# The final RMSNorm of the last expert: all twelve row tiles loaded in expert 15, behind the scatter of expert 14, and moved by the sync queue

**Profiler page.** The page is one execution under the profiler, slowest core; times in us unless marked ns, Lnnn a source line. Parts: engine busy times, 40 slices in busy tenths (PEclk is TensorE's granted clock), DMA queues, the critical chain, the costliest instruction groups (busy, mean ns, idle before and its releaser), DMA issues. The chain is left out here.

```text
span 2151.0 us, 32511 instructions
## 1 busy us (share of the span) xinstructions
PE 1948.6 (91%) x12036; PEld 1738.0 (81%) x12036; DVE 1447.0 (67%) x2115; ACT 1084.8 (50%) x1603; POOL 571.6 (27%) x435
## 2 busy tenths in 40 slices
PE   6998897998888989988887599999999999999993
PEld 5887676787778978765776599999999999999993
DVE  2124944997762348979644677777777877787775
ACT  4233325887572143237632355555555565565573
POOL 2434335330853014354520111101100111111232
PEclk9999998999997999988888699999999999999997
DMA  5223222000003142220024477777777777777885
GB/s 189 92 90 122 79 78 79 1 1 1 17 25 127 60 186 98 75 102 1 16 94 157 137 240 242 244 248 249 253 259 246 244 261 259 245 248 262 284 291 192
DMA packets 55881, 327.78 MB, mean 152 GB/s; under 512 B 6576, under 2 KB 6704, under 8 KB 25200
## 3 DMA queue, kind: packets, MB, share of 16 engines
q1 hardware_dynamic: 34704, 251.33, 32.4%
q0 software_dynamic: 21088, 75.25, 11.4%
HBM read 291.16 MB, written 35.39 MB: 152 GB/s over the span
## 5 line engine op out<-in xcount | busy, mean ns | idle before, releaser
L1944 PE MATMUL psum<-xT,whi 128*128 128x384 f32 x1024 | 295.0, 360 | 1.4 <-DVE xT L1470 1.4
L1944 PE MATMUL psum<-xT,whi_x 128*128 128x384 f32 x1024 | 293.8, 359 | 0.0
L1612 PE MATMUL psum<-ht_hi,whi 128*128 128x512 f32 (+1 forms) x648 | 257.9, 398 | 19.7 <-DVE ht_lo L1079 11.4
L1496 DVE TENSOR_TENSOR wlo_x<-wraw_x,whi_x 128x2048 fp32r<-128x2048 f32 x96 | 218.3, 2286 | 57.6 <-ACT whi_x L993 57.6
L1945 PE MATMUL psum<-xT,wlo 128*128 128x192 f32 x1024 | 257.0, 251 | 0.0
L1945 PE MATMUL psum<-xT,wlo_x 128*128 128x192 f32 x1024 | 256.4, 250 | 0.0
L429 POOL TENSOR_TENSOR wlo<-wraw,whi 128x2048 fp32r<-128x2048 f32 x39 | 183.6, 4708 | 249.5 <-ACT whi L671 249.5
L1614 PE MATMUL psum<-ht_hi,wlo 128*128 128x512 f32 (+1 forms) x648 | 246.1, 380 | 0.0
L1613 PE MATMUL psum<-ht_lo,whi 128*128 128x512 f32 (+1 forms) x648 | 246.1, 380 | 0.0
L1496 DVE TENSOR_TENSOR wlo<-wraw,whi 128x2048 fp32r<-128x2048 f32 x94 | 213.3, 2283 | 20.9 <-ACT whi L993 20.9
L1945 PEld LDWEIGHTS psum<-xT,wlo 128*128 128x128 f32 x1024 | 196.5, 192 | 0.6
(11 more groups left out here) (344 smaller groups left out, 4528.7 us busy)
## 6 DMA issues: line engine op xcount, KB each, us to landing
wraw<-moe_chunks SPq DMA_DIRECT2D x96, 1024.0 KB, 4.9
wraw_x<-moe_chunks SPq DMA_DIRECT2D x96, 1024.0 KB, 6.0
wraw<-w_in_chunks SPq DMA_DIRECT2D x39, 1024.0 KB, 4.9
wraw<-w_out_chunks SPq DMA_DIRECT2D x8, 1024.0 KB, 6.5
xin<-x POOLq DMA_DIRECT2D x12, 512.0 KB, 5.1
x<-x POOLq DMA_DIRECT2D x6, 1024.0 KB, 7.1
acc_scratch<-x POOLq DMA_DIRECT2D x12, 512.0 KB, 2.9
h_scratch<-h POOLq DMA_DIRECT2D x12, 512.0 KB, 3.7
```

Of the source, the lines that this page charges most:

```text
L1496: tt(moe_lo[i % 4], moe_raw[i % 4].rearrange("p (k n) -> p k n", k=KT), moe_hi[i % 4].bitcast(F32), ALU.subtract).then_inc(w_lo_done, 1)
L1612: mm(out, wh, xh, start=first, stop=False, **kw)
L1944: mm(bank[:, 0:2 * TOK], hi[:, k, cols], xT[:, k, :], start=(k == 0), stop=False)
```

**Old kernel.**

| | before |
|---|---|
| time, median of 3 runs | 2152.39 us (2152.35 to 2153.03) |
| the profiled execution: its time, its span | 2152.78 us, 2151.0 us |
| TensorE busy | 1948.6 us, 91% |
| VectorE busy | 1447.0 us, 67% |
| ScalarE busy | 1084.8 us, 50% |
| GpSimd busy | 571.6 us, 27% |
| last matmul starts at | 2124.12 us |
| last store of rows issued at | 2137.96 us |

**Reference program.**

```python
h = rmsnorm(x, norm2_g[l])
x = x + expert_choice_ffn(h, w_router[l], w_gate[l], w_up[l], w_down[l])   # 16 experts
return rmsnorm(x, final_g)

# in expert_choice_ffn: each expert takes its cap tokens with the highest gates
xe = xf[idx]
hid = silu(xe @ w_gate[e]) * (xe @ w_up[e])
ye = (hid @ w_down[e]) * gate
out = zeros.at[idx].add(ye)
```

**Patch.** Tiles 0 to 11 are all loaded in expert 15, after the scatter of expert 14, on the sync queue that also brings the weights: tile 0 behind chunk 9, tile 1 behind chunk 10, tiles 2 and 3 behind chunk 11, the others after chunks 8 and 9 have been split. The stores of tiles move to the same queue. The rows of expert 14 are no longer gathered, normalized and stored a second time. The squares and the norms of the tiles move to steps `j` = 7, 8 and 9 of expert 15 in groups of four; norms 0 to 3 stand after the split of chunk 11 and norms 4 to 11 between the two down halves of the rows of expert 15. Expert 14 runs in the loop.

The diff, cut to its core:

```diff
-        fix_s = at("fix_s", S0 + 16, [P, D])
-        fix_p = at("fix_p", S0 + 20, [64, D])
+        fin2 = at("fin2", S0 + 16, [P, 2, D])
...
-            if t < 7:
-                return fin[:, t, :]
-            return moe_raw[(t - 7) // 2][:, D * ((t - 7) % 2):D * ((t - 7) % 2 + 1)]
+            if t < 9:
+                return fin[:, t, :] if t < 7 else fin2[:, t - 7, :]
+            return moe_raw[(t - 9) // 2][:, D * ((t - 9) % 2):D * ((t - 9) % 2 + 1)]
+        norm_order = ((0, 1, 2, 3), (4, 5, 6, 7), (14, 15, 8, 9, 10, 11), (16, 17))
+        def squared(n):
+            order = [i for group in norm_order for i in group]
+            return order.index(n) + 1
...
+            def load_final(t):
+                if t >= 6:
+                    sp.wait_ge(fss, squared(t - 6))
+                sp.dma_start(final_tile(t), acc_dram[t * P:(t + 1) * P, :]).then_inc(y_in[t % 6], 16)
+            def store_final(t):
+                sp.wait_ge(fy, t + 1)
+                sp.dma_start(y[t * P:(t + 1) * P, :], final_tile(t)).then_inc(y_out, 16)
             with sp.Fori(0, NE - 1) as e:
                 for j in range(ECH):
                     load_moe(e, j)
+            last = NE - 1
             for j in range(ECH - 4):
-                sp.wait_ge(w_lo_done, (NE - 1) * ECH + MOE_CHUNK + j + 1)
-                sp.dma_start(moe_raw[j % 4], w_moe[(NE - 1) * ECH + moe_src[j + 4]]).then_inc(moe_raw_in[j % 4][0], 16)
+                chunk_split(sp, last, j)
+                sp.dma_start(moe_raw[j % 4], w_moe[last * ECH + moe_src[j + 4]]).then_inc(moe_raw_in[j % 4][0], 16)
+                if j == 5:
+                    sp.wait_ge(scattered, last + 1)
+                for t in {5: (0,), 6: (1,), 7: (2, 3)}.get(j, ()):
+                    load_final(t)
+            for j in (8, 9):
+                chunk_split(sp, last, j)
+                for t in ((4, 5, 6), (7, 8, 9, 10, 11))[j - 8]:
+                    load_final(t)
+            for t in range(NT):
+                store_final(t)
...
-            def load_final(t):
-                if t >= 6:
-                    pool.wait_ge(fss, t - 5 + (2 if t >= 13 else 0))
-                pool.dma_start(final_tile(t), acc_dram[t * P:(t + 1) * P, :]).then_inc(y_in[t % 6], 16)
-            def store_final(t):
-                pool.wait_ge(fy, t + 1)
-                if t >= 6:
-                    pool.wait_ge(y_out[t % 6], 16)
-                pool.dma_start(y[t * P:(t + 1) * P, :], final_tile(t)).then_inc(y_out[t % 6], 16)
-            def expert(e, loads=()):
+            def expert(e):
                 pool.wait_ge(xturn, (e + 1) * 4)
                 gather(e + 1)
-                for t, j in enumerate(loads):
-                    chunk_split(pool, e, j)
-                    load_final(t)
                 pool.wait_ge(cur_ready, e + 1)
                 pool.wait_ge(ys_done, e * 2 + 3)
...
-                for i in range(6 if loads else 0):
-                    pool.wait_ge(y_in[i], 32 if i == 0 else 16)
...
-            with pool.Fori(0, NE - 2) as e:
+            with pool.Fori(0, NE - 1) as e:
                 expert(e)
-            expert(NE - 2, (5, 6, 7, 9, 10, 11, 11))
-            last = NE - 1
             def rows_at(ap):
                 return bass.IndirectOffsetOnAxis(ap=ap[:, 0:1], axis=0)
-            pool.indirect_dma_start(out=fix_s[:, :], out_offset=None, in_=acc_dram, in_offset=rows_at(si_s)
-                                    ).then_inc(fix_in, 16)
-            pool.indirect_dma_start(out=fix_p[:, :], out_offset=None, in_=acc_dram, in_offset=rows_at(si_p)
-                                    ).then_inc(fix_in, 16)
             pool.wait_ge(xturn, 4 * NE)
             pool.indirect_dma_start(out=xe_s[:, :], out_offset=None, in_=acc_dram, in_offset=rows_at(gi_s)
                                     ).then_inc(end_in, 16)
             pool.indirect_dma_start(out=xe_p[0:64, :], out_offset=None, in_=acc_dram, in_offset=rows_at(gi_p)
                                     ).then_inc(end_in, 16)
-            for t in range(4):
-                store_final(t)
-            chunk_split(pool, last, 8)
-            load_final(7)
-            load_final(8)
-            store_final(4)
-            chunk_split(pool, last, 9)
-            load_final(9)
-            load_final(10)
-            store_final(5)
-            chunk_split(pool, last, 10)
-            load_final(11)
-            for t in range(6, NT):
-                store_final(t)
-            for i in range(6):
-                pool.wait_ge(y_out[i], 32)
-            pool.wait_ge(fixed, 2)
-            pool.indirect_dma_start(out=y, in_=fix_s[:, :], in_offset=None, out_offset=rows_at(fi_s)
-                                    ).then_inc(fix_out, 16)
-            pool.indirect_dma_start(out=y, in_=fix_p[:, :], in_offset=None, out_offset=rows_at(fi_p)
-                                    ).then_inc(fix_out, 16)
-            pool.wait_ge(fix_out, 32)
+            pool.wait_ge(y_out, 16 * NT)
             pool.wait_ge(end_done, 1)
...
-            squares_at = {(NE - 2, 7): (0,), (NE - 2, 8): (1,), (NE - 2, 9): (2,), (NE - 2, 11): (3,),
-                          (NE - 1, 0): (4, 5), (NE - 1, 1): (6,), (NE - 1, 6): (12,), (NE - 1, 7): (13,),
-                          (NE - 1, 8): (7, 8), (NE - 1, 9): (9, 10)}
-            squared = []
...
+                if squared(n) > 1:
+                    act.wait_ge(fss, squared(n) - 1)
+                act.activation(junk[0:src.shape[0], 0:src.shape[1]], src, ACT.Square, accum_out=out).then_inc(fss, 1)
+            def roots(n, src, out):
+                act.wait_ge(fms, n)
+                act.activation(out, src, ACT.Sqrt).then_inc(frms, 1)
+            def final_stage(e, j):
+                if j == 9:
+                    roots(1, small[:, 1, 0:4], small[:, 2, 0:4])
+                for n in {7: (0,), 8: (1, 2, 3), 9: (4, 5, 6, 7)}.get(j, ()):
+                    final_square(n)
+                if j == 9:
+                    roots(2, small[:, 1, 4:8], small[:, 2, 4:8])
...
-                    for n in squares_at.get((e, j), ()) if unrolled else ():
-                        final_square(n)
-                    if unrolled and (e, j) == (NE - 1, 2):
-                        act.wait_ge(fms, 1)
-                        act.activation(small[:, 2, 0:7], small[:, 1, 0:7], ACT.Sqrt).then_inc(frms, 1)
-                        act.activation(mark2[0:1, 14:15], mark2[0:1, 0:1], ACT.Silu)
-                    if last and j == 8:
-                        act.activation(mark2[0:1, 13:14], mark2[0:1, 0:1], ACT.Sqrt)
+                    if unrolled:
+                        final_stage(e, j)
...
-                        for n in ((14, 15, 11), (16, 17))[half]:
-                            if n == 17:
-                                end_roots(0)
-                            final_square(n)
                         if half == 0:
-                            act.wait_ge(fms, 2)
-                            act.activation(small[:, 2, 7:NT], small[:, 1, 7:NT], ACT.Sqrt).then_inc(frms, 1)
-                            act.activation(small[:, 6, 0:1], small[:, 5, 0:1], ACT.Sqrt).then_inc(frms, 1)
-                            act.activation(small[0:64, 6, 1:2], small[0:64, 5, 1:2], ACT.Sqrt).then_inc(frms, 1)
+                            for n in norm_order[2]:
+                                final_square(n)
+                            roots(3, small[:, 1, 8:NT], small[:, 2, 8:NT])
                         else:
-                            end_roots(1)
+                            final_square(16)
+                            roots(4, small[0:64, 5, 5:6], small[0:64, 6, 5:6])
+                            final_square(17)
+                            roots(5, small[:, 5, 3:4], small[:, 6, 3:4])
...
+            def mean_squares(a, b):
+                ts(small[:, 1, a:b], small[:, 0, a:b], 1.0 / D, EPS, ALU.mult, ALU.add).then_inc(fms, 1)
+            def roots_in(n, a, b):
+                dve.wait_ge(frms, n)
+                own.link(dve.reciprocal(small[:, 3, a:b], small[:, 2, a:b]))
+            def final_norm(t):
+                stt(out=final_tile(t), in0=final_tile(t), scalar=small[:, 3, t:t + 1], in1=gain[:, :],
+                    op0=ALU.mult, op1=ALU.mult).then_inc(fy, 1)
+            def final_stage(e, j):
+                if j == 9:
+                    dve.wait_ge(fss, squared(3))
+                    mean_squares(0, 4)
+                    roots_in(1, 0, 4)
+                    for t in range(4):
+                        final_norm(t)
+                    dve.wait_ge(fss, squared(7))
+                    mean_squares(4, 8)
...
-                    if last and j == 2:
-                        dve.wait_ge(fss, 7)
-                        ts(small[:, 1, 0:7], small[:, 0, 0:7], 1.0 / D, EPS, ALU.mult, ALU.add).then_inc(fms, 1)
-                    if last and j == 3:
-                        dve.tensor_copy(fi_s[:, :], idx_s[:, NE - 2:NE - 1])
```

(96 more changed lines are left out.)

**After the run.** Run time stayed within half a per cent, down by 0.13%.

The changed kernel takes 2148.73 us (median of 20 runs, 2146.49 to 2150.31), the kernel before 2151.86 us in as many runs of the same series; the ratio is 0.9987, 95% interval 0.9981 to 0.9993. That is 3.1 us, where 7 were forecast.

The account below looks back on a forecast made before the run. Norms between expert 15's weight splits and a chain of stores bound the end. VectorE's terms from 2102.6 reach 2129.6, last store 2129.9 against 2137.96, 8 us earlier; less one microsecond, 7 us: 2145.4 us, range 2141.5 to 2150.

Parts of the forecast that it names:

- TensorE would lose its idle time and slow clock, about 8 us: Expert 15, no norms before step 9: TensorE sheds 5.8 us idleness, some 2 us slow clock; last matmul about 8 us earlier.
- TensorE's end isn't the end: Behind the last matmul: all twelve norms, 1.2 us each, still stand behind the split of chunk 11.
- The split of chunk 11 at 2102.6: Expert 15's last weight split, put at 2102.6, with all twelve norms behind it.
- From there VectorE is the path: After chunk 11's split, VectorE's norms, row halves and waits run from 2102.6 to 2129.6; last store issued about 2129.9.
- the first mean and root: VectorE's path directly after chunk 11's split: mean and root with its table, about 2 us.
- One microsecond off for the shared DMA queue: Tiles 2, 3 and chunk 11 share a full DMA queue; cuts the gain from 8 to 7 us.
- The rival that the tiles on the sync queue come too late for the split: Sync queue delays chunk 11 or tiles, ScalarE waits before its split; end about 2157; chance of slower 0.06.

**Why the forecast had the direction right and the size too large.**

The measured 2148.73 us lie inside the range of 2141.5 to 2150, and the gain is 3.1 us where 7 were forecast. In the eight profiles expert 15 starts up to 2.9 us apart, so the times below are counted from its first matmul.

**Main cause of the measured gain.** The stores of the second norm no longer stand between VectorE's last norm and the last store of rows: the last store is issued 1.11 us after that norm instead of 2.95, which is 1.8 of the 3.1 us. Cut alone from the kernel before, this pair of stores gave 1.95 us at the last store, and the kernel took 2149.1 us instead of 2151.4. With such a pair put back into the changed kernel, where it costs more (3.5 us), the kernel took 2151.34 us, as before. Another 0.3 us is VectorE's end, and 1.0 us lies behind the last store.

**TensorE would lose its idle time and slow clock, about 8 us: half right.** The last matmul came 3.9 us earlier. Another 4.0 us were lost again to a wait for the split of chunk 11 (2.06 us idle, then matmuls of 0.63 instead of 0.39 us; the mean granted clock of the 5 us window with this wait was 0.83). With the squares of tiles 0 to 3 moved behind that split, the last matmul came the full 7.9 us earlier.

**TensorE's end isn't the end: right.** Those further 4.0 us of TensorE moved the last store by 0.9 us.

**The split of chunk 11 at 2102.6: the step that failed.** It ended 48.57 us after the first matmul of expert 15 instead of the 41.6 that the forecast implied, 7 us late. The forecast put this time down without a sum; the only thing that it had ScalarE wait for in front of a split was a late transfer. What held ScalarE was its own program order: its high part of chunk 10 stands behind the product of the last gate and up chunk, for which it waited 4.45 us, and its high part of chunk 11 also behind the squares of tiles 0 to 3, some 4.6 us. With these squares behind the split, it ended 4.2 us earlier (44.40). The other 2.8 us stayed, and no run moved the product's wait, so its share is argued from the order of the rows alone.

**From there VectorE is the path: only half of it.** The length came out near the forecast: 25.2 us from the split's end to the last norm's end, where 27.0 were summed (the terms as written give 26.9). Most of the difference is the first mean and root, 0.6 us instead of 2, as the table load ran beside the split. The last store then followed by 1.11 us instead of 0.3, as GpSimd was held 1.80 us by the issue of the store ahead of it. Together, 7 us late, 1.8 us shorter and 0.8 us longer behind the norm make 6 us: the last store came 2.1 us earlier instead of 8.1. But VectorE isn't the path by itself. ScalarE squares tiles 4 to 7 in as much time as VectorE needs for norms 0 to 3. With those four norms cut to 16 columns VectorE waited 3.9 us for the squares, and the time did not move (2148.74 us). What could be shortened was the way to the first root: with the split put ahead of the squares, the root came only 0.9 us earlier; with three of the squares moved into ScalarE's idle time as well, it came 4.2 us earlier, and the kernel took 2143.62 us. So the missing gain lay in squares that were queued behind the product of the last gate and up chunk, though three of their tiles were there earlier: in that last run their squares ran ahead of the product.

**One microsecond off for the shared DMA queue: not seen.** In the changed kernel no square and no high part of chunks 10 or 11 waited for a transfer. The rival that the tiles on the sync queue come too late for the split didn't happen; the split was late by ScalarE's program order.

**What stays open** is the 1.0 us behind the last store: 13.0 and 12.9 us in the kernel before and its variant, 12.0 to 12.2 in the changed kernel and all of its variants. The last store lands 3.5 us after its issue in either kernel, so the microsecond lies behind the landing. Two more stores or nine more semaphores in the changed kernel left this part at 12.2 and 12.1 us, and the kernel before without the pair left it at 12.9. Which other part of the change sets it (the queue that moves the tiles, expert 14 in the loop) wasn't tried.

The Trainium skill, "Perfetto Trace Analysis", section Optimization Strategy, advises to look for the gaps on the engine to be optimized and at what blocks it there. The traces agree in that VectorE's waits of 2.35 and 3.03 us for `whi_x` name ScalarE; they also show that what stood in front of them there was other work of ScalarE, not a transfer of weights.

**What to carry to other kernels.**

When work is moved to where it can no longer hurt the matmuls, follow each engine's program order to the end, not only data and buffers: an operation that could run stands behind one that can't. Two engines that hand a group of tiles to each other can each look like the path; take work off one alone and see whether anything moves before speeding it up. In a chain of stores at the end, look for stores that wait until earlier ones have landed: here the last store was issued 6.2 us after the pair ahead of it had started, part of which lay beside the norms, and cutting the pair brought the last store forward by 1.95 us.

**What the runs showed of the hardware.**

A table load of ScalarE took 1.28 us. With the squares of tiles 0 to 3 moved behind the split of chunk 11, the load started at 2107.66 and the root behind it at 2108.96, 1.30 us later. The Trainium skill, "ScalarE: Activation LUTs", section What ACT_TABLE_LOAD costs, gives about 1.28 us for the load, which agrees, and about 1.38 us more for a drain. That second part doesn't show in this trace, in which the load also starts directly behind the last square.

The store of the 64 prompt rows of expert 15 took GpSimd 1.80 us to issue in the changed kernel, where VectorE's last norm ran beside it, and 0.90 us in the kernel before, where the norm had ended. It took 1.79 us in the kernel before without the pair of stores, again beside the norm, and 0.90 us again with a pair put back into the changed kernel. VectorE's norm may be the cause; no run moved it alone.
